# GpSimd instead of VectorE for the weights' low parts beside the one-hot tiles

## The edit

GpSimd makes the rests of all `expert_u` tiles up to number 68, so 27 more than before, and VectorE none of these. In GpSimd's program the new ones stand ahead of the first gather. TensorE's and ScalarE's programs are the same.

```diff
-    on_pool = set(range(slab_of["query", 1], slab_of["up", UP_PER_HEAD * HEADS + 2]))
+    on_pool = set(range(slab_of["query", 1], slab_of["up", KEPT_BACK] + 1))
...
                 part = b - 1 - UP_PER_HEAD * (BIAS_HEAD + 1)
                 if 0 <= part < 2 * BIAS_PARTS:
                     bias_rows(part)
+        for b in range(UP_PER_HEAD * HEADS, KEPT_BACK + 1):
+            ahead(slab_of["up", b])
         for e in range(2 * SLOTS):
             gather(e)
```

## The program it belongs to

```python
def chunk_fn(hc):                       # 128 tokens
    q = (hc @ w_query).reshape(128, 8, 256)
    s1 = einsum('chk,nk->chn', q[..., :128], keys_1); s2 = einsum('chk,nk->chn', q[..., 128:], keys_2)
    v1, i1 = top_k(s1, 16); v2, i2 = top_k(s2, 16)
    cand = v1[..., :, None] + v2[..., None, :]       # 256 candidates of each token and head
    top_s, pos = top_k(cand, 16)
    experts = (i1 * 128 + i2)[pos]                   # of 16384 experts
    gate = softmax(top_s)
    act = gelu(einsum('chkd,cd->chk', expert_u[experts], hc))
    return einsum('chk,chkd->cd', gate * act, expert_v[experts])
```

## Where the time went without the edit

| what | value |
|---|---|
| median of 3 runs | 2670.83 us |
| profiled execution: time | 2667.95 us |
| profiled execution: span | 2665.7 us |
| TensorE busy | 2555.6 us, 96% |
| VectorE busy | 1866.9 us, 70% |
| ScalarE busy | 982.2 us, 37% |
| GpSimd busy | 550.5 us, 21% |
| DMA | 505.33 MB, 190 GB/s |
| stretch 680 to 740 us: TensorE, VectorE, ScalarE, GpSimd busy | 60.00, 59.85, 43.75, 0.00 us |

### Its profile

The page is one execution under the profiler, slowest core; times in us unless marked ns, Lnnn a source line. Parts: engine busy times, 40 slices in busy tenths (PEclk is TensorE's granted clock), DMA queues, the critical chain, the costliest instruction groups (busy, mean ns, idle before and its releaser), DMA issues.

```text
span 2665.7 us, 31763 instructions
## 1 busy us (share of the span) xinstructions
PE 2555.6 (96%) x12199; PEld 2153.9 (81%) x12199; DVE 1866.9 (70%) x3417; ACT 982.2 (37%) x1328; POOL 550.5 (21%) x399
## 2 busy tenths in 40 slices
PE   4999899999999999999999999999989998999997
PEld 3887699899998888888878887888878655788886
DVE  7997889788995788888888887554334666544433
ACT  3233333226773333333333335332223543332221
POOL 0000145552001444444433321000010002000000
PEclk9999999999999999999999999999999999999999
DMA  7422544986667999999999992232232211222221
GB/s 280 179 91 83 199 129 132 157 184 219 222 237 259 321 329 332 332 331 333 340 378 381 382 363 98 95 103 95 95 109 87 95 48 40 87 101 98 95 95 47
DMA packets 190486, 505.33 MB, mean 190 GB/s; under 512 B 17633, under 2 KB 84833, under 8 KB 188545
## 3 DMA queue, kind: packets, MB, share of 16 engines
q1 hardware_dynamic: 127152, 304.60, 33.8%
q0 software_dynamic: 40576, 144.07, 16.8%
q10 hardware_dynamic: 22608, 54.64, 5.6%
HBM read 457.37 MB, written 45.88 MB: 189 GB/s over the span
## 4 chain that ended last, share of the span: by engine, by line
PE 86%; DVE 8%; ACT 2%; issue 1%; DMA 1%; ACTq 1%; POOL 0%; SPq 0%; DVEq 0%
PE bank L345 27%; PE bank L347 26%; PE bank L346 26%; PE bank L519 3%; DVE conv L1184 2%; PE bank L646 1%; PE bank L622 1%; ACTq L827 1%; DVE ada_acc L1088 1%; DVE w_lo L1100 1%; ACT w_hi L703 1%; PE bank L630 1%; PE bank L456 1%; DMA raw<-ada_w_dram 0%; DVE rstd L1116 0%
## 5 line engine op out<-in xcount | busy, mean ns | idle before, releaser
L345 PE MATMUL bank<-h_hi,w_hi 128*128 128x512 f32 (+1 forms) x2336 | 877.2, 376 | 24.8 <-DVE h_lo L1143 9.7
L347 PE MATMUL bank<-h_hi,w_lo 128*128 128x512 f32 (+1 forms) x2336 | 859.3, 368 | 0.0
L346 PE MATMUL bank<-h_lo,w_hi 128*128 128x512 f32 (+1 forms) x2336 | 858.8, 368 | 0.0
L1100 DVE TENSOR_TENSOR w_lo<-raw,w_hi 128x1024 fp32r<-128x1024 f32 x423 | 521.6, 1235 | 430.4 <-ACT w_hi L703 427.1
L703 ACT CAST w_hi<-raw 128x1024 fp32r<-128x1024 f32 x480 | 502.8, 1049 | 664.2 <-PE bank L347 574.9
L345 PEld LDWEIGHTS bank<-h_hi,w_hi 128*128 128x128 f32 x2336 | 442.7, 190 | 88.0 <-issue 26.8
L346 PEld LDWEIGHTS bank<-h_lo,w_hi 128*128 128x128 f32 x2336 | 442.6, 189 | 54.5 <-issue 1.9
L347 PEld LDWEIGHTS bank<-h_hi,w_lo 128*128 128x128 f32 x2336 | 441.6, 189 | 53.2
L345 PE MATMUL bank<-w_hi,act_hi 128*128 128x512 f32 x768 | 304.5, 396 | 6.9 <-DVE act_lo L1433 6.3
L347 PE MATMUL bank<-w_hi,act_lo 128*128 128x512 f32 x768 | 300.3, 391 | 0.0
L346 PE MATMUL bank<-w_lo,act_hi 128*128 128x512 f32 x768 | 300.0, 391 | 0.0
(11 more groups left out here) (239 smaller groups left out, 2742.0 us busy)
## 6 DMA issues: line engine op xcount, KB each, us to landing
raw<-expert_u_dram SPq DMA_DIRECT2D x128, 512.0 KB, 5.3
raw<-expert_v_dram SPq DMA_DIRECT2D x128, 512.0 KB, 7.9
raw<-ffn_gate_up_dram SPq DMA_DIRECT2D x88, 512.0 KB, 3.2
raw<-w_in_dram SPq DMA_DIRECT2D x52, 512.0 KB, 3.2
raw<-ada_w_dram SPq DMA_DIRECT2D x48, 512.0 KB, 4.9
g_scratch<-stage ACTq DMA_DIRECT2D x12, 2048.0 KB, 7.1
g_tile<-g_scratch SPq DMA_DIRECT2D x32, 768.0 KB, 12.6
raw<-ffn_down_dram SPq DMA_DIRECT2D x44, 512.0 KB, 3.3
```

Of the source, the lines that this page charges most:

```text
L345: te.matmul(out, a_hi, b_hi, start=start, stop=False)
L346: te.matmul(out, a_hi, b_lo, start=False, stop=False)
L347: te.matmul(out, a_lo, b_hi, start=False, stop=stop).then_inc(sm["blocks"], 1)
L1100: ve.tensor_tensor(w_lo[:, k % SPLIT_SLOTS, :], raw[:, i % RAW_SLOTS, :], w_hi[:, k % SPLIT_SLOTS, :].bitcast(F32), ALU.subtract).then_inc ...
```

## On the chip

Slower: a run takes 1.2% more time than it did.

The change makes the kernel slower: 2698.53 us (median of 4 runs, 2697.65 to 2699.98) against 2670.18 us for the kernel before (median of 4 runs, 2659.20 to 2672.23). The medians differ by 28.35 us. The ratio of the means is 1.0115, with a 95% interval of 1.0087 to 1.0143.

What follows compares the result with a forecast made beforehand. It took TensorE to bound the one-hot stage before the change and VectorE, held by GpSimd, after it. 2670.8 + 24 (holds) - 4 (one-input operations) + 1 (late gathers) = 2692 us, range 2673 to 2702, 8 times in 10.

Steps and rivals of the forecast that it cites:

- TensorE bounds the stage, and time taken off VectorE gives nothing back: One-hot stage: TensorE needs 7.76 us for four groups, VectorE 7.66 with a rest; taking 1.14 us off VectorE gains nothing.
- A rest on GpSimd stops VectorE for 2.23 us, a tile then needs 8.75 us, and 24 tiles cost 24 us: One-hot stage: GpSimd's rest holds VectorE's one-hot operations, so VectorE becomes the bound, 0.99 us over TensorE's 7.76 per tile.
- 4 us off, for one chance in four that operations with one tensor input run on beside GpSimd: One-hot stage: short one-input operations hide up to about 1 us of each hold; chance one in four, 4 us off.
- The late gathers at the turn cost 1 us: Turn to the next stage: the first six gathers start about 200 us later, where other transfers queue; 1 us added.
- The strongest way to the other side, 2669 us: One-hot stage: holds fall beside operations not needing what GpSimd holds, TensorE's pace stays, first groups gain 2 us.
- the forecast's 21 us: Whole kernel: the predicted loss, 24 us for holds, 4 off for one-input operations, 1 added for late gathers.

## Afterwards

### Why the prediction came out as it did

The main cause of the slowdown: GpSimd's subtraction of 2.4 us holds VectorE's one-hot operations for 2.1 us in each tile. VectorE then needs 8.65 us for a tile in place of 7.66 and sets the pace where TensorE, at 7.73 us, had set it. This makes 22.2 of the 30.1 us between the two profiled executions, 20.1 in the one-hot stage and 2.1 just ahead of it. With the columns of GpSimd's rests cut to 64 and nothing else changed, the one-hot stage went from 207.1 us back to 186.1, against 187.0 before the change. The remaining 7.9 us come from the burst of six gathers at the turn to the `expert_v` stage.

- *TensorE bounds the stage, and time taken off VectorE gives nothing back.* Right. In the kernel before, one-hot products started every 1.93 or 1.94 us from the third group to the last. With the hold shortened, VectorE waited for TensorE ahead of nearly every group (91 waits) and the stage kept its length to 1 us.
- *A rest on GpSimd stops VectorE for 2.23 us, a tile then needs 8.75 us, and 24 tiles cost 24 us.* Right in the mechanism, slightly too large. In the chain of waits of the kernel after, two tiles take 17.31 us, so one takes 8.65, which is 0.92 us over TensorE's 7.73 and not 0.99. For the first two tiles TensorE still led: the chain passes through its products until 635.22 us. With GpSimd making every second rest the stage grew by 8.0 us.
- *4 us off, for one chance in four that operations with one tensor input run on beside GpSimd.* They do not: four of them took 3.19 us beside it and 1.10 alone. The Trainium skill, page "SBUF — State Buffer", section "SBUF: two separate sides", says that the ports which VectorE and GpSimd share are locked for a whole instruction, against VectorE operations with two SBUF inputs and against those in a mode that uses both ports. The trace agrees for the operations with two inputs, with 2.2 us of hold in the routing stage. The one-input compare was held too, for 2.1 us; in which mode it ran no trace shows.
- *The late gathers at the turn cost 1 us.* This is the step that failed, in size. They cost 7.9 us in the change. With the gathers made late and nothing else changed, the turn grew by 8.8 us and the kernel took 2677.72 us against 2668.04. With the gathers put back to their old place in the change, the turn shrank to its old length, and the kernel took 2692.49 us. The prediction saw that other transfers queue there but did not set 3.15 MB against what the DMA engines had left: in the kernel before they were 94% busy there, and TensorE's first `expert_v` block hangs on one load in SyncE's queue, which took 16.50 us in place of 8.62.
- *The strongest way to the other side, 2669 us, if the holds fall beside operations that don't need what GpSimd holds.* It did not come about: in the one-hot stage VectorE now runs nothing but one-hot operations, and both kinds of them are held.

By stages the forecast's 21 us stand against 30.1 us between the two spans: 1.8 too much for the holds (24 against 22.2), 4 taken off for nothing, and 6.9 too little at the turn. That the first of these errors made up for part of the others is luck. So is some of the closeness of the end result, 2692 against 2698.53 us, as the medians lie 28.35 us apart and not 30.1.

### What to carry to other kernels

Before work moves from VectorE to GpSimd to relieve it, look in the trace for a place where both run: if VectorE's operations are held there, the move costs VectorE GpSimd's time (2.1 us for each rest) in place of its own (1.14), and pays only where VectorE runs operations that aren't held, or is idle. Relief is worth only what the stage's bound gives back: where TensorE sets the pace it is nothing, and an added 1 us for each tile can turn the bound over. A transfer that moves with the program order of its queue lands somewhere else: set the DMA time that it needs against what is left there.

### What the runs showed of the hardware

- A VectorE operation of the one-hot stage waits out GpSimd's whole subtraction (2.4 us, for one short operation 2544 ns in place of 334), and when two of these follow each other with no gap it waits for both: 5.31 us for a one-hot operation of 0.68 us.
- Not all VectorE operations are held, and GpSimd waits too where it comes second. In the routing stage of the kernel before, two reductions of VectorE that ran while GpSimd's subtraction did kept to their 1.2 us. That subtraction had met a two-input operation at its start and took 3.48 us in place of 2.4. Timeline, kernel before:

```profile
426.94 1.22 DVE L1383 TENSOR_TENSOR rest<-rest,top_f 128x1024 f32<-128x1024 f32 x1
426.94 3.48 POOL L1657 TENSOR_TENSOR w_lo<-raw,w_hi 128x1024 fp32r<-128x1024 f32 x1 [2.26 <-ACT w_hi L703]
428.07 1.21 DVE L1387 TENSOR_REDUCE sel_i<-cand 128x64 f32<-128x1024 f32 x1
429.20 1.21 DVE L1387 TENSOR_REDUCE sel_i<-rest 128x64 f32<-128x1024 f32 x1
```

- The one-input compare is among the operations that are held. The Trainium skill, page "VectorE: DVE Perf Modes", section "The perf-mode tier table (the rule you actually need)", gives such operations on float32 in SBUF twice the rate of two-input ones. A one-input multiplication of 1024 columns took 754 ns in the kernel before and a two-input operation 1224, 1.6 times as long, which points the same way.
- A burst of six gathers slows transfers of another queue that start beside it. With the gathers late, the three `g_tile` loads took 17.5 us to land instead of 7.9, and the next load of SyncE's queue was 9.86 us in issuing instead of 3.01.
